# Forget heads: selecting matmuls on row halves, squares split in two fp32r parts, scores one pair later

### Which function is being tuned?

```python
def rms_norm(x, gain):
    y = xf * lax.rsqrt(jnp.mean(xf * xf, axis=-1, keepdims=True) + EPS)
    return y * gain

fo = forgetting_attention(rms_norm(heads(fq, 16), fox_q_norm),
                          rms_norm(heads(fk, 16), fox_k_norm), heads(fv, 16), log_f)
# in forgetting_attention, per block of 128 queries; cum = cumsum(log_f)
logits = einsum('bhqd,bhkd->bhqk', qi, kh) * scale + ci[..., None] - cum[:, :, None, :]
logits = where(key_pos <= q_pos, logits, -inf)
o = einsum('bhqk,bhkd->bhqd', softmax(logits), vh)
```

### What does the change do?

The squares of a forget head's chunk are split by VectorE into a high and a low fp32r part (`fox_sq`), and the statistics are two fp32r passes, two slots later than the one float32 matmul. The cumulated logarithms and the selection are stored twice, in rows 0 to 63 and 64 to 127, and each head's selecting matmul reads 64 rows. Scores, scales, turns and values of each pair stand eight slots later; `fox_q` and `fox_k` get a third buffer.

```diff
--- before.py
+++ after.py
@@ -96,14 +96,14 @@
         put(18 + k, "x_norm", k)
     base = 4 * FIRST["fq"]
     for p in range(PAIRS):
-        put(base + 8 * p + 5, "norm", 2 * p)
-        put(base + 8 * p + 9, "norm", 2 * p + 1)
         for half in range(2):
-            put(base + 8 * p + 23, "fox_pv", 2 * p + half)
+            put(base + 8 * p + 5 + 4 * half, "fox_sq", 2 * p + half)
+            put(base + 8 * p + 7 + 4 * half, "norm", 2 * p + half)
+            put(base + 8 * p + 31, "fox_pv", 2 * p + half)
         for j in range(8):
-            put(base + 8 * p + 14 + j // 2 * 2, "fox_score", 8 * p + j)
-            put(base + 8 * p + 15 + j // 2 * 2, "fox_scale", 8 * p + j)
-            put(base + 8 * p + 16 + j // 2 * 2, "fox_turn", 8 * p + j)
+            put(base + 8 * p + 22 + j // 2 * 2, "fox_score", 8 * p + j)
+            put(base + 8 * p + 23 + j // 2 * 2, "fox_scale", 8 * p + j)
+            put(base + 8 * p + 24 + j // 2 * 2, "fox_turn", 8 * p + j)
 
     base = 4 * FIRST["rk"]
     for h in range(RET_HEADS):
@@ -220,8 +220,8 @@
         var, rstd, newton = carve(512), carve(512), carve(512)
         common = used[0]
         fox_raw = carve(1024).rearrange("p (b s) -> p b s", b=2)
-        fox_q = carve(1024).rearrange("p (b s) -> p b s", b=2)
-        fox_k = carve(1024).rearrange("p (b s) -> p b s", b=2)
+        fox_q = carve(1536).rearrange("p (b s) -> p b s", b=3)
+        fox_k = carve(1536).rearrange("p (b s) -> p b s", b=3)
         logits = carve(1024).rearrange("p (b s) -> p b s", b=2)
         prob = carve(1024).rearrange("p (b s) -> p b s", b=2)
         x_square = [sq[:, 0, :], sq[:, 1, :], prob[:, 0, :], prob[:, 1, :]]
@@ -324,7 +324,7 @@
         o_hi, o_lo = sem("o_hi"), sem("o_lo")
         rotated, rotated_dve = sem("rotated"), sem("rotated_dve")
         ret_sq, ret_gated = sem("ret_sq"), sem("ret_gated")
-        sq_hi, sq_lo = sem("sq_hi"), sem("sq_lo")
+        sq_hi, sq_lo, fox_sq = sem("sq_hi"), sem("sq_lo"), sem("fox_sq")
         merge_done = sem("merge_done")
         m_hi, m_lo = sem("m_hi"), sem("m_lo")
         out_tile = sem("out_tile")
@@ -390,7 +390,7 @@
 
             if n in FOX_NORMS:
                 p = n // 2
-                return [fox_raw[:, n % 2, :]], [(fox_q if n % 2 == 0 else fox_k)[:, p % 2, :]], S
+                return [fox_raw[:, n % 2, :]], [(fox_q if n % 2 == 0 else fox_k)[:, p % 3, :]], S
             if n in RET_NORMS:
                 tiles_ = [ret_o[n % 2][:, e, :] for e in range(2)]
                 return tiles_, tiles_, S
@@ -632,15 +632,13 @@
                         if j in RET_NORMS:
                             pe.wait_ge(sq_lo, HEAD_TILES * (j - RET_NORMS[0] + 1))
                         elif j in FOX_NORMS:
-                            pe.wait_ge(sq_ready, squares_by(j, 0))
+                            pe.wait_ge(fox_sq, j + 1)
                         else:
                             pe.wait_ge(sq_lo, split_squares_by(j, t - 1))
                         for e in range(t):
-                            if j in FOX_NORMS:
-                                last = mm(ps[:, STAT, :], avg[:, 0, :], sq[:, j % 2, :], start=True, stop=True)
-                                continue
                             for a in range(2):
-                                last = mm(ps[:, STAT, 0:width], avg_r[:, 1, :], sq_r[:, a, e, 0:width],
+                                last = mm(ps[:, STAT, 0:width], avg_r[:, 0 if j in FOX_NORMS else 1, :],
+                                          sq_r[:, a, 1 if j in FOX_NORMS else e, 0:width],
                                           start=(e == 0 and a == 0), stop=(e == t - 1 and a == 1))
                         last.then_inc(stat_ready, 1)
                     elif what == "fox_score":
@@ -654,11 +652,12 @@
                         pe.wait_ge(cum_ready, 1)
                         for e in range(2):
                             rows = slice(FOX_DIM * e, FOX_DIM * (e + 1))
-                            mm(ps[:, SCORE + e, 0:P * (r + 1)], fox_q[rows, pair % 2, r * P:(r + 1) * P],
-                               fox_k[rows, pair % 2, 0:P * (r + 1)], start=True, stop=False)
+                            mm(ps[:, SCORE + e, 0:P * (r + 1)], fox_q[rows, pair % 3, r * P:(r + 1) * P],
+                               fox_k[rows, pair % 3, 0:P * (r + 1)], start=True, stop=False)
                         for e in range(2):
-                            mm(ps[:, SCORE + e, 0:P * (r + 1)], pick_r[:, head + e:head + e + 1].to_broadcast([P, P]),
-                               cum_r[:, 0:P * (r + 1)], start=False, stop=True).then_inc(sc_done, 1)
+                            rows = slice(FOX_DIM * e, FOX_DIM * (e + 1))
+                            mm(ps[:, SCORE + e, 0:P * (r + 1)], pick_r[rows, head + e:head + e + 1].to_broadcast([FOX_DIM, P]),
+                               cum_r[rows, 0:P * (r + 1)], start=False, stop=True).then_inc(sc_done, 1)
                     elif what == "fox_turn":
                         r = fox_at(j)[1]
                         if j >= 2:
@@ -1258,9 +1257,13 @@
                     cum = fox_k[0:FOX_HEADS, 0, :]
                     link(nc.vector.tensor_tensor_scan(cum, ones_f[0:FOX_HEADS, :], lf, 0.0, ALU.mult, ALU.add))
                     nc.vector.tensor_tensor(pick_r[:], ident[:, 0:FOX_HEADS], ident[:, 32:32 + FOX_HEADS], ALU.add)
+                    link(nc.vector.tensor_tensor(stat[:], ident[:, 64:64 + FOX_HEADS], ident[:, 96:96 + FOX_HEADS], ALU.add))
+                    nc.vector.tensor_tensor(pick_r[:], f(pick_r[:]), stat[:], ALU.add)
                     link(nc.vector.tensor_scalar(cum_r, mask_w, 0.0, None, ALU.mult))
                     link(nc.vector.tensor_copy(cum_r[0:FOX_HEADS, :], cum))
-                    nc.vector.tensor_tensor(cum_r[32:32 + FOX_HEADS, :], cum, f(cum_r[0:FOX_HEADS, :]),
+                    nc.vector.tensor_copy(cum_r[64:64 + FOX_HEADS, :], cum)
+                    nc.vector.tensor_tensor(cum_r[32:32 + FOX_HEADS, :], cum, f(cum_r[0:FOX_HEADS, :]), ALU.subtract)
+                    nc.vector.tensor_tensor(cum_r[96:96 + FOX_HEADS, :], cum, f(cum_r[0:FOX_HEADS, :]),
                                             ALU.subtract).then_inc(cum_ready, 1)
                 elif kind in ("o_fox", "o_ret", "o_mem"):
                     b = ("o_fox", "o_ret", "o_mem").index(kind)
@@ -1328,6 +1331,13 @@
                         nc.vector.tensor_tensor(dst[:, 1, :], b, cos, ALU.mult)
                         link(nc.vector.tensor_tensor(rot2[:], a, sin, ALU.mult))
                         nc.vector.tensor_tensor(dst[:, 1, :], dst[:, 1, :], rot2[:], ALU.add).then_inc(rotated_dve, 1)
+                    elif what == "fox_sq":
+                        dve.wait_ge(sq_ready, squares_by(j, 0))
+                        if j:
+                            dve.wait_ge(stat_ready, sum_no["norm", j - 1] + 1)
+                        link(nc.vector.tensor_copy(sq_r[:, 0, 1, :], sq[:, j % 2, :]))
+                        nc.vector.tensor_tensor(sq_r[:, 1, 1, :], sq[:, j % 2, :], f(sq_r[:, 0, 1, :]),
+                                                ALU.subtract).then_inc(fox_sq, 1)
                     elif what == "mem_sq":
                         square_lo(j % 2, M)
                     elif what == "mem_split":
@@ -1598,8 +1608,8 @@
                     pool.wait_ge(ret_gated, HEAD_TILES * (n - RET_NORMS[0] + 1))
                 else:
                     pool.wait_ge(tile_dve, count_before(READ_BY_DVE, chunk_of_norm(n) + 1))
-                if n in FOX_NORMS and n >= 4:
-                    pool.wait_ge(sc_done, 8 * (n // 2 - 1))
+                if n in FOX_NORMS and n >= 6:
+                    pool.wait_ge(sc_done, 8 * (n // 2 - 2))
                 if n == MK_NORMS[0]:
                     pool.wait_ge(pv_done, FOX_HEADS + RET_HEADS * HEAD_TILES)
                 if n in MQ_NORMS and n >= MQ_NORMS[2]:
```

### What did one profiled run look like?

One profiled execution on the slowest core, in us unless ns is written; L12 is line 12 of the kernel. 1 busy time (PEld: TensorE's weight loads), 2 busy tenths in 40 slices (PEclk: granted clock), 3 DMA queues, 4 the chain that ended last, 5 costly groups with the idle time before them and its releaser, 6 DMA issues.

```text
span 1261.5 us, 16518 instructions
## 1 busy us (share of the span) xinstructions
PE 1194.0 (95%) x5511; PEld 946.5 (75%) x5511; DVE 738.5 (59%) x1054; ACT 676.8 (54%) x1033; POOL 320.7 (25%) x279
## 2 busy tenths in 40 slices
PE   7989999999999999999999999999957999999995
PEld 5766666668787778778888777777846888888884
DVE  4746656532323465543555554345366999999994
ACT  5446666662222243344535445622245888888884
POOL 3046555400001263442004353000001122222222
PEclk9999999999999999999999999999977999999998
DMA  6211111113233222223234521124375999999992
GB/s 241 94 67 50 51 34 51 51 34 103 98 101 109 84 88 79 76 84 116 85 100 135 167 78 56 50 83 162 101 266 174 351 388 391 386 385 382 385 386 32
DMA packets 57081, 194.07 MB, mean 154 GB/s; under 512 B 9280, under 2 KB 10048, under 8 KB 56896
## 3 DMA queue, kind: packets, MB, share of 16 engines
q1 hardware_dynamic: 51504, 183.13, 40.2%
q0 software_dynamic: 5232, 9.98, 3.4%
q10 hardware_dynamic: 288, 0.21, 0.1%
HBM read 189.61 MB, written 12.58 MB: 160 GB/s over the span
## 4 chain that ended last, share of the span: by engine, by line
PE 86%; ACT 4%; POOL 3%; issue 3%; DVE 2%; DMA 1%; ACTq 0%; POOLq 0%; SPq 0%; DVEq 0%
PE ps L568 39%; PE ps L775 21%; PE ps L561 11%; ACT work L828 2%; PE ps L657 2%; PE ps L677 2%; PE ps L701 1%; PE ps L688 1%; PE ps L576 1%; PE ps L752 1%; PE ps L725 1%; PE ps L660 1%; PE ps L640 1%; PE ps L550 1%; ACT big L828 1%
## 5 line engine op out<-in xcount | busy, mean ns | idle before, releaser
L568 PE MATMUL ps<-h_split,w_split 128*128 128x512 f32 x1752 | 444.5, 405 | 3.2 <-issue 1.5
L568 PEld LDWEIGHTS ps<-h_split,w_split 128*128 128x128 f32 x1752 | 325.2, 189 | 92.6 <-issue 27.3
L1178 DVE TENSOR_TENSOR w_split<-big,w_split 128x1024 fp32r<-128x1024 f32 x137 | 190.2, 1390 | 172.6 <-ACT w_split L828 171.7
L775 PE MATMUL ps<-h_split,o_split 128*128 128x512 f32 x1152 | 274.3, 396 | 3.9 <-DVE h_split L1533 2.4
L775 PEld LDWEIGHTS ps<-h_split,o_split 128*128 128x128 f32 x1152 | 216.8, 190 | 48.8 <-DVE h_split L1533 4.6
L828 ACT ACTIVATE h_split<-big 128x1024 fp32r<-128x1024 f32 (+1 forms) x200 | 206.5, 1043 | 84.0 <-PE ps L775 39.5
L1533 DVE TENSOR_TENSOR h_split<-big,h_split 128x1024 fp32r<-128x1024 f32 x192 | 229.1, 1221 | 25.1 <-ACT h_split L828 20.5
L828 ACT ACTIVATE w_split<-big 128x1024 fp32r<-128x1024 f32 x137 | 144.2, 1053 | 115.0 <-PE ps L568 57.2
L568 PE MATMUL ps<-o_split,w_split 128*128 128x512 f32 (+1 forms) x768 | 156.7, 363 | 1.1 <-DVE work L1249 0.9
L568 PEld LDWEIGHTS ps<-o_split,w_split 128*128 128x128 f32 x768 | 131.0, 189 | 23.8 <-issue 1.9
L828 ACT ACTIVATE work<-ps 128x512 f32<-128x512 f32 (+1 forms) x96 | 51.3, 540 | 121.3 <-PE ps L568 42.7
(11 more groups left out here) (206 smaller groups left out, 1186.4 us busy)
## 6 DMA issues: line engine op xcount, KB each, us to landing
big<-in_experts SPq DMA_DIRECT2D x192, 512.0 KB, 6.7
big<-in_w SPq DMA_DIRECT2D x137, 512.0 KB, 3.3
big<-in_xT SPq DMA_DIRECT2D x4, 512.0 KB, 7.2
big<-in_x SPq DMA_DIRECT2D x1, 2048.0 KB, 7.6
out_x<-big SPq DMA_DIRECT2D x4, 512.0 KB, 4.0
h<-big SPq DMA_DIRECT2D x4, 512.0 KB, 6.1
work<-in_decay POOLq DMA_DIRECT2D x4, 256.0 KB, 3.0
big<-in_memT SPq DMA_DIRECT2D x1, 1024.0 KB, 5.6
```

What stands on the lines that cost most here:

```text
L568: last = mm(out, w[:, k * P:(k + 1) * P], x[:, a, k, :], start=(k == 0 and n == 0), stop=(k == KT - 1 and n == 2))
L775: last = mm(ps[:, first_bank + half, :], x[:, a, kk, :], w[:, half * 512:(half + 1) * 512], start=(kk == 0 and n == 0), stop=(kk == depth ...
L1178: nc.vector.tensor_tensor(w_split[:, 1, c % SPLIT, :], raw[:, c % RAW, :], f(w_split[:, 0, c % SPLIT, :]), ALU.subtract).then_inc(lo_ready, 1)
```

### How long did it take before?

| what | value |
|---|---|
| time, median of 3 | 1263.08 us (1263.02 to 1263.68) |
| profiled execution | 1263.34 us, its span 1261.5 us |
| TensorE busy | 1194.0 us (95%) |
| VectorE, ScalarE, GpSimd busy | 738.5, 676.8, 320.7 us |
| chain that ended last | 86% TensorE |
| stretch from 100 to 238 us (pairs in steady state) | TensorE 136.19, VectorE 84.07, ScalarE 89.01, GpSimd 74.25 of 138 us |
| stretch from 238 to 278.6 us (the last scores, among gates) | TensorE 36.02 of 40.6 us |
| TensorE's granted clock in both | 1.00 |

### Faster or slower?

The kernel now needs 2.5% more time.

| | before | after |
|---|---|---|
| time, median | 1263.38 us (1263.02 to 1264.03, 4 runs) | 1294.76 us (1293.81 to 1296.82, 4 runs) |
| ratio | 1 | 1.0248, 95% interval 1.0235 to 1.0262 |
| profiled execution, span | 1263.34 us, 1261.5 us | 1293.81 us, 1292.0 us |

The account below looks back on a forecast made before the run. TensorE was taken to bound the sixteen-head stretch. Gains of 7, 5 and 3.9 us less losses of 8 and 1 us gave 7 us gained, so 1256 us, expected within 1249.5 to 1261.

Parts of the forecast that it names:

- Two fp32r passes in place of a float32 statistics matmul: Statistics matmuls on TensorE: two fp32r passes should cost about half, saving 0.43 us for each of 16, 7 us.
- The two selecting matmuls overlap on separate row halves: Selecting matmuls, 0.57 us in the widest block, should overlap; scaled over four widths, 0.6 us a pair, 5 us gained.
- The first score's wait of 3.9 us goes, 8 us of new waits come in the first pairs, and 1 us at the gates: Both ends: later scores remove 3.9 us waiting for GpSimd; serial norms add 8 us, scores among sigmoid gates 1 us.
- In the steady part GpSimd's chain of about 9.5 us fits in 10.6 us a norm: Steady pairs: GpSimd's norm chain fits in the 10.6 us per norm that remain; no loss counted there.
- The way to the other side: Late VectorE split costs 1 us each norm, longer start stall, selecting matmuls don't overlap: 1268 us; chance of slower 0.07.

### Why was the prediction wrong?

The forecast was 1256 us, 7 us faster; measured were 1294.8 us against 1263.4, 31 us slower. The main cause is not on TensorE. It is the order of work in the lists of ScalarE and VectorE: with ScalarE's root moved behind the next chunk's square and weight split, and nothing else altered, the changed kernel took 1276.0 us, 18.8 us of the 31 less. The statistics came two slots later and VectorE got the split of the squares as a new step; either alone, with the later scores and the row halves kept, brings most of the loss. With the later scores, the row halves and the old float32 statistics in their old slots the kernel took 1269.5 us; with the statistics two slots later 1290.2 us (20.7 more); with the split but the old slots 1292.7 us (23.2 more); with both, the change, 1294.8 us.

- *Two fp32r passes in place of a float32 statistics matmul save 0.43 us, 16 times.* The size was right for TensorE's own work: from the statistics' start to the scores behind the next six projection matmuls it took 2.35 us before (200.52 to 202.87) and 1.93 us after (205.25 to 207.18). None of it reached the end, as TensorE came to wait.
- *The two selecting matmuls overlap on separate row halves, 0.6 us a pair, 5 us.* The total was right: with that part alone the kernel took 1259.1 us against 1264.0, 4.8 us less. That it came out so close is partly luck: a steady pair gained 0.85 us (22.02 instead of 22.87 us) and the gates took some of it back. Nor is the overlap where it was looked for: for the widest block the step from the selecting matmuls' start to the transposes rose from 0.57 to 0.73 us, while the step from the scores' start to theirs fell from 1.06 to 0.57 us. They now start beside the scores. The Trainium skill, "TensorEngine Tiling (Array Packing)", section "When to Use Tiling", names a contraction of 64 rows as the case for two row tiles; the 4.8 us agree.
- *The first score's wait of 3.9 us goes, 8 us of new waits come in the first pairs, and 1 us at the gates.* The kind was right, the size too small. The later scores alone cost 10.4 us over the kernel with row halves (1269.5 against 1259.1 us): statistics that waited 5.3 us and transposes that waited 2.6 us in the first pairs, transposes that waited 8.2 us among the gates instead of 5.4 us, and a granted clock of 0.84 from 92 to 125 us, where it was 0.95 with the row halves alone. In the whole change the statistics alone waited 11.0 us for the split of the squares in the first pairs, against 8 us foretold for all waits there.
- *In the steady part GpSimd's chain of about 9.5 us fits in 10.6 us a norm.* This is the step that failed. The chain does fit, as GpSimd stood idle 5.6 and 6.0 us before the two norms of one pair, but it was the wrong test: it weighed one engine's chain against the period and left out where the pieces stand in the in-order lists of ScalarE and VectorE. A pair's period rose from 22.87 to 25.9 us, where the forecast needed two norms of 10.6 us, 21.2 us. In the slot where the statistics now stand, ScalarE's root of 1.9 us comes just ahead of the next chunk's square and weight split. VectorE's weight split starts that much later, its score reduction is behind it, and the next pair's first score waits 1.8 us for the reduction, the transposes behind it another 0.8 us; behind these waits the granted clock falls, once a pair. With the root put behind the weight split in ScalarE's list (1276.0 us), the score no longer waits in the steady pairs, though others do: TensorE's idle time fell from 3.1 to 2.5 us a steady pair, and the granted clock there came back from 0.93 to 1.00.
- *The way to the other side: VectorE's split too late for the statistics in the steady part as well, 1 us a norm, 1268 us.* That wait is real where the split was put in front of the old slots (1292.7 us), and its steady price was right: 1.1 to 1.4 us at each of the last eleven norms, with the clock at 1.00 in the steady pairs. The start was undersized: 16.8 us of waits at the first five norms, with a granted clock of 0.84 and 0.80. Where the change put the statistics, two slots later, they do not wait in the steady pairs; the wait passed on to the scores and transposes.
- *The clock* had no term in the sum. In the first pairs it was granted at 0.91 and from 114 to 266 us at 0.96, where the kernel before had 0.98 and 0.99. Counting the time at the lower level, 1.2 GHz, as half speed, its share is an estimated 11 us of the 31. With the statistics late and no split, two neighbouring pairs with the same waits took 24.6 us at 1.00 and 26.2 us at 0.93, so a wait can cost more than its length.

What stays open: how the 25.3 us divide between the order of the lists, VectorE's 1.1 us of new work a norm, and its overlap with GpSimd. With GpSimd held back so that the weight split never met it, the split fell from 2.35 to 1.23 us, but the kernel took 1308.5 us, as other VectorE operations met GpSimd instead and the norm chain grew. The root behind the weight split was tried only with the split of the squares in place, not with the late float32 statistics.

### What carries over to other kernels?

When a step moves by a slot in a static schedule, follow what every in-order engine does right behind it, above all the producers of the main stream (here the square and the weight split), and not only whether its own chain fits in the period. Moving a step later to give its inputs time also moves its consumers, here ScalarE's root, and those may land in front of work that had been early. Where the main engine is at 99%, work taken from it is worth its length at most, while a wait put into it costs its length and may cost clock as well, so the saving must leave the others' lists as they were; the row halves did just that, and are the part that gained.

### What did the runs show of the hardware?

VectorE's weight split, with two inputs in on-chip memory, took 2.35 us where it began 0.02 us after a GpSimd operation of 1.29 us, and 1.21 to 1.23 us where it met none. The Trainium skill, "SBUF — State Buffer", section "SBUF: two separate sides", describes an exclusive lock on the port pair of the two engines: whichever starts first holds it for the whole instruction, and the other is blocked. The trace agrees, 2.35 us being 0.17 us short of 1.29 + 1.23 us. It works the other way too: GpSimd's `TENSOR_SCALAR` of the 16 norms took a mean of 1.38 us after and 0.73 us before, with the same shape. The weight split is not the only one to meet it: with GpSimd held back, a VectorE `CAST` took 1.49 us instead of 0.41 us and a `TENSOR_SCALAR` 1.35 us instead of 0.49 us. VectorE's reduction of the widest scores, which reads `ps`, took 0.68 us each time in the changed kernel's steady pairs, beside a GpSimd operation too (187.05 us).

The granted clock fell behind short waits that stood close together. After the waits of 1.77 and 0.76 us before 188.40 and 189.72 us, the windows of the changed kernel read:

```profile
188.00:190.00 2.00, 0.84 (x8) 0.70 (x9) 1.64 (x6) 2.00 (x6) 1.92 (x2) 0.82 0.73 262
190.00:192.00 2.00, 1.98 (x9) 1.61 (x9) 1.97 (x6) 0.04 (x1) 0.43 (x1) 0.50 0.00 0
192.00:194.00 2.00, 2.00 (x8) 1.39 (x7) 1.00 (x6) 1.85 (x6) 0.00 (x0) 0.83 0.00 0
```

From 190 to 192 us TensorE was busy at half its clock, 1.2 GHz. The kernel before, at the same place of its pairs with waits of 0.32 us only, kept 1.00 from 115 to 240 us. A single wait need not do it: the kernel before kept 1.00 through waits of 1.60 and 1.89 us among the gates. Nor do the same waits always: with the statistics late and no split, waits of 1.0, 0.8 and 0.5 us stood in every steady pair, and the clock fell to 0.93 in some pairs and stayed at 1.00 in others.
